# Asking by name for ScalarE's activation table sets in a two-layer diffusion trunk

## Chip, cores and metric

The kernel runs on one core of a Trainium2 chip. The metric is the device time of one execution in microseconds, as the median of several runs. The engines are TensorE (PE, with its weight loads as PEld), VectorE (DVE), ScalarE (ACT), GpSimd (POOL) and SyncE (SP), which issues nearly all transfers.

## The reference

One inference step runs 256 tokens (128 of a prompt, 128 latents) of width 1024 through two layers. Cut to what matters here:

```python
def trunk_layer(x, cond, p, cache):
    ada = jax.nn.silu(cond) @ p['ada_w'] + p['ada_b']
    sh_m, sc_m, g_m, sh_f, sc_f, g_f = jnp.split(ada[:, None, :], 6, axis=-1)
    hm = rms_norm(x, p['norm_mix_w']) * (1.0 + sc_m) + sh_m
    m, st = token_mixer(hm, p, cache)
    x = x + g_m * m
    hf = rms_norm(x, p['norm_ffn_w']) * (1.0 + sc_f) + sh_f
    return x + g_f * hier_moe(hf, p), st
```

`token_mixer` is one input projection, four head groups (gated delta rule, retention, neighbourhood attention, short convolution) and one output projection. Queries and keys are normalised per head, the outputs of the delta rule and of retention too. `hier_moe` sends each token to two of 32 gated-MLP experts. Every normalisation is `x * lax.rsqrt(mean + EPS)`, gates are `silu`, decays and softmax are `exp`, and the delta rule's gate has a `softplus`.

## The kernel before

Both layers are one loop (`Fori`) on each engine, written out by hand in program order; every dependence across engines, and many within one, is a semaphore. An engine runs its instructions strictly in the order written, so a wait holds all that follows on it. The stages of a layer are:

- adaptive shifts and scales by PE from streamed weights, with the first RMS norm beside them (L926 to L949);
- the input projection in 12 units, where ScalarE rounds each weight unit (`unit_high`, L975) and copies results out of PSUM (`copy_unit`, L979), some with a Silu;
- the norm of queries and keys (L1016 to L1021), neighbourhood attention, retention and its head norm (L1062, L1064);
- the delta rule with its triangular inverse by levels (L1068 to L1084) and its gated norm (L1088 to L1093);
- the output projection (PE L753), the second RMS norm (the same lines L939 and L941, called a second time) and the router;
- eight turns of four experts each (PE L815, L826), fed by a ring of transfers that is refilled as PE frees it.

ScalarE has no reciprocal square root here. Each one is a logarithm followed by an exponential, with a semaphore of its own between the two:

```python
go(rstd[:], bank(1 if n == 1 else 5, TOK), ACT.Ln, bias=EPS, scale=1.0 / D_MODEL).then_inc(chain_act, 1)
act.wait_ge(chain_act, links.next())
go(rstd[:], rstd[:], ACT.Exp, scale=-0.5).then_inc(sem["norm_rs"], 1)
```

The names in the rows: `arena` is the working memory of all stages, `ps` is PSUM, `rstd` the RMS norm's factor, `hT` the features by token, `param` a layer's small parameters, `ring` and `ring_all` the slots for streamed weights, `most` the fullest expert's count on which the layer branches.

Of the kernel before, what the change touches and what calls it, by code (L numbers as in the profile page):

```python
# [24 lines left out]
ACT = mybir.ActivationFunctionType  # L25
# [56 lines left out]
def head_landed(l, n):  # L82

    j = n % RING
    return l * (16 * HEAD_SLOTS // RING + 16 * PIECE_DMAS[j] * QUADS) + 16 * (n // RING + 1)
# [12 lines left out]
def in_load(i):  # L98
    return ADA_FIRST + i
# [57 lines left out]
def build_trunk(nc, src, dst):  # L157
    with ExitStack() as ctx:
# [69 lines left out]
        def A(name):  # L228
            return arena[:, ARENA[name]]
# [82 lines left out]
        def bank(b, width=512):  # L312
            return ps[:, b, 0:width]
# [4 lines left out]
        def unit_slot(v):  # L318

            return 1 + v // 3, slice(v % 3 * 2 * P, (v % 3 + 1) * 2 * P)  # L320

        def tiles768(ap, cols):
            return ap.rearrange("p (k n) -> p k n", k=KT)[:, :, cols]

        def proj_bank(u):
            return (u + 2) % 8
# [3 lines left out]
        def rise(layer, name, n):  # L330

            return layer * PER[name] + n
# [16 lines left out]
        def _(sp):  # L349
# [16 lines left out]
            def head_slot(l, i):  # L366
                name, part, width, _, _ = loads[i]
                if name == "w_tok":
                    return src[name][l], width
                if name == "w_out":  # L370
                    return src[name][l][:, part:part + width], width
                return src[name][l, part], width

            def slot_free(l, i):

                if i < HEAD_SLOTS:
                    _, _, _, name, n = loads[i]
                    sp.wait_ge(sem[name], rise(l, name, n))
                else:
                    sp.wait_ge(sem["piece_mm"], rise(l, "piece_mm", i - HEAD_SLOTS + 1))  # L380
# [534 lines left out]
        @block.scalar  # L915
        def _(act):
            go = nc.scalar.activation
            act.wait_ge(cond_in, 16)
            act.wait_ge(cond_zero, 1)
            go(condp[:, :, 2 * (ADA_TILES - 1):2 * ADA_TILES], condT, ACT.Silu).then_inc(cond_e, 1)  # L920
            act.wait_ge(const_in, 32)
            with act.Fori(0, DEPTH) as l:
                links = Links()

                act.wait_ge(sem["layer_done"], rise(l, "layer_done", 1))
                go(norm, xT[:].rearrange("p k t -> p (k t)"), ACT.Square).then_inc(sem["norm_sq"], 1)  # L926

# [39 lines left out]
                def unit_high(v):  # L967

                    i, cols = unit_slot(v)
                    if v % 3 == 0:  # L970
                        n = in_load(i)
                        act.wait_ge(slot_in[n % RING], head_landed(l, n))
                    if v > 1:
                        act.wait_ge(sem["proj_mm"], rise(l, "proj_mm", v + 2))
                    go(pw_hi[v % 2], tiles768(ring[in_load(i) % RING][:], cols), ACT.Copy).then_inc(sem["p_hi"], 1)  # L975

                def copy_unit(u, out, how=ACT.Copy):
                    act.wait_ge(sem["proj_mm"], rise(l, "proj_mm", u + 1))
                    go(out, bank(proj_bank(u)), how).then_inc(sem["proj_act"], 1)  # L979
# [19 lines left out]
                unit_high(5)  # L999
                copy_unit(7, A("natqk")[:, 512:1024])  # L1000
                unit_high(6)
                copy_unit(8, zr, ACT.Silu)
                unit_high(7)
                copy_unit(9, A("retqk")[:, 0:512])
# [4 lines left out]
                unit_high(10)  # L1009
                act.wait_ge(sem["conv_dve"], rise(l, "conv_dve", 1))  # L1010
                go(A("qkv"), A("qkv"), ACT.Silu).then_inc(sem["silu_act"], 1)
                unit_high(11)
                copy_unit(13, A("sx"))

# [94 lines left out]
                def gathered(q):  # L1109

                    act.wait_ge(sem["ga_mm"], rise(l, "ga_mm", 2 * q + 1))
                    go(xg[:, q % 2, 0:4, :].rearrange("p k c -> p (k c)"), bank(5), ACT.Copy).then_inc(sem["ga_act"], 1)
                    act.wait_ge(sem["st_mm"], rise(l, "st_mm", q + 1))
                    go(sel_t[:, q % 2, :], ps[:, 7, TOK:2 * TOK], ACT.Copy).then_inc(sem["st_act"], 1)
# [2 lines left out]
                act.wait_ge(sem["flag"], rise(l, "flag", 1))  # L1117
                fullest = act.value_load(most[0:1, 0:1], min_val=0, max_val=TOK)
                with act.If(fullest < CAP + 1):
                    gathered(0)  # L1120
                    for q in range(QUADS):
                        act.wait_ge(sem["piece_mm"], rise(l, "piece_mm", PIECES * q + 2))
                        go(g_silu, bank(4, FF), ACT.Silu).then_inc(sem["silu"], 1)  # L1123
                        if q < QUADS - 1:
                            gathered(q + 1)
                        act.wait_ge(sem["d_mm"], rise(l, "d_mm", q + 1))
                        if q > 0:
                            act.wait_ge(sem["sc_mm"], rise(l, "sc_mm", q))
                        go(ysb[:, 0:512], bank(5), ACT.Copy).then_inc(sem["y_act"], 1)
# [674 lines left out]
```

## Time and profile before

| | us |
|---|---|
| median of three runs | 1202.91 (1200.58 to 1204.09) |
| span of the profiled execution | 1199.9 |
| PE busy | 915.3 (76%) |
| VectorE busy | 342.2 (29%) |
| ScalarE busy | 240.2 (20%) |
| GpSimd busy | 97.0 (8%) |
| share of PE in the chain that ended last | 45% |
| share of transfers in that chain | 33% |
| share of ScalarE in that chain | 4% |

No device time of the profiled execution is listed apart from its span; the median of the runs is 3.0 us over the span. A busy time is the sum over the instructions of an engine, so it says how full an engine is, not what the end waits for. The chain that ended last is followed back from the last instruction, at each step to what released it: only time on that chain can be won back directly. The granted clock of PE is given as a share of full speed: 1.00 is the level of 2.4 GHz and 0.50 that of 1.2 GHz.

### The profile page before, as it was taken

How to read it: one execution, taken by the hardware profiler on the slowest of the kernel's cores; microseconds unless marked ns; L12 is line 12 of the kernel's file. 1: busy time of each engine (PE TensorE's matmuls, PEld its weight loads, DVE VectorE, ACT ScalarE, POOL GpSimd, SP SyncE). 2: the span in 40 equal slices, each digit the busy share in tenths (PEclk: the TensorE clock that was granted, in tenths of full speed). 3: DMA queues.
4: the chain of work that ended last, by engine and by line, in shares of the span. 5: the costliest groups of instructions: out<-in, count | busy, mean ns of one | idle time of the engine just before them, and what ended most of it. 6: DMA issues, size and time to landing. Idle time of an engine off the chain costs nothing.

```text
span 1199.9 us, 19230 instructions
## 1 busy us (share of the span) xinstructions
PE 915.3 (76%) x8292; PEld 664.5 (55%) x8292; DVE 342.2 (29%) x633; ACT 240.2 (20%) x394; POOL 97.0 (8%) x101
## 2 busy tenths in 40 slices
PE   4489957898878877777666898769889697777775
PEld 3369946788665433333253897658777553333331
DVE  0136552545124000000012555444451410000001
ACT  2325352112122000000022344412130310000000
POOL 0000110414001000000000001123220010000000
PEclk8789977898988988888887899788999798888888
DMA  9935460110093999999996346301003769999996
GB/s 387 429 143 200 155 251 5 38 41 2 10 410 125 410 409 409 409 408 409 416 421 285 146 170 250 145 29 45 10 2 140 281 255 409 409 409 409 409 409 268
DMA packets 56666, 299.03 MB, mean 249 GB/s; under 512 B 2432, under 2 KB 2432, under 8 KB 51840
## 3 DMA queue, kind: packets, MB, share of 16 engines
q1 hardware_dynamic: 56160, 296.67, 61.8%
q8 instruction: 70, 1.15, 0.4%
q0 software_dynamic: 416, 1.05, 0.3%
q14 instruction: 20, 0.16, 0.0%
HBM read 295.61 MB, written 2.10 MB: 248 GB/s over the span
## 4 chain that ended last, share of the span: by engine, by line
PE 45%; DMA 33%; DVE 7%; issue 6%; ACT 4%; SPq 2%; POOL 1%; DVEq 0%; POOLq 0%; ACTq 0%
DMA ring_all<-in_moe 27%; PE ps L815 7%; DMA param<-in_param 5%; PE ps L753 5%; PE ps L512 4%; PE ps L514 4%; PE ps L513 4%; PE ps L607 4%; PE ps L488 3%; PE ps L704 3%; PE ps L793 2%; POOL arena L1634 1%; PE ps L765 1%; SPq L388 1%; PE ps L572 1%
## 5 line engine op out<-in xcount | busy, mean ns | idle before, releaser
L815 PE MATMUL ps<-ring_all,arena 128*32 128x512 f32 x1024 | 159.6, 782 | 98.0 <-DMA ring_all<-in_moe 96.5
L815 PEld LDWEIGHTS ps<-ring_all,arena 128*32 128x32 f32 x1024 | 38.6, 136 | 210.5 <-DMA ring_all<-in_moe 114.0
L512 PE MATMUL ps<-arena_r 128*128 128x256 f32 x384 | 109.9, 286 | 10.4 <-DVE ring_r L1215 10.4
L514 PE MATMUL ps<-arena_r,ring_r 128*128 128x256 f32 x384 | 110.4, 287 | 0.0
L513 PE MATMUL ps<-hT_r,arena_r 128*128 128x256 f32 x384 | 108.6, 283 | 0.0
L1543 DVE TENSOR_TENSOR arena<-ps,arena 128x256 f32<-128x256 f32 x16 | 6.8, 424 | 304.8 <-ACT arena L1123 304.8
L512 PEld LDWEIGHTS ps<-arena_r 128*128 128x128 f32 x384 | 74.3, 194 | 10.6 <-DVE ring_r L1215 10.6
L448 PE MATMUL ps<-ring,condp 128*32 128x128 f32 x1536 | 56.3, 296 | 24.3 <-DMA ring<-in_ada_w 16.4
L514 PEld LDWEIGHTS ps<-arena_r,ring_r 128*128 128x128 f32 x384 | 73.6, 192 | 0.0
L513 PEld LDWEIGHTS ps<-hT_r,arena_r 128*128 128x128 f32 x384 | 73.5, 191 | 0.0
L793 PEld LDWEIGHTS ps<-arena 128*128 128x128 f32 x512 | 62.8, 204 | 16.3 <-issue 16.3
L1215 DVE TENSOR_TENSOR ring_r<-ring,arena_r 128x2048 fp32r<-128x2048 f32 x24 | 54.8, 2290 | 57.4 <-ACT arena_r L975 57.2
L793 PE MATMUL ps<-arena 128*128 128x128 f32 x512 | 65.8, 290 | 4.4 <-DVE arena L1530 4.4
L1634 POOL TENSOR_TENSOR arena<-arena,const 128x512 f32<-128x512 f32 x56 | 60.4, 1094 | 103.0 <-DVE arena L1372 44.9
L826 PE MATMUL ps<-ring_all,arena 128*32 128x512 f32 x512 | 58.7, 595 | 12.5 <-DVE arena L1547 9.5
L1123 ACT ACTIVATE arena<-ps 128x256 f32<-128x256 f32 x16 | 6.1, 383 | 309.0 <-PE ps L815 309.0
L607 PE MATMUL ps<-arena 128*64 128x64 f32 x1664 | 58.9, 228 | 11.9 <-POOL arena L1634 10.6
L753 PE MATMUL ps<-hT,ring 128*128 128x256 f32 x256 | 59.1, 393 | 8.5 <-DVE hT L1434 8.5
L607 PEld LDWEIGHTS ps<-arena 128*64 128x64 f32 x1664 | 53.4, 141 | 18.8 <-issue 8.3
L448 PEld LDWEIGHTS ps<-ring,condp 128*32 128x32 f32 x1536 | 44.5, 119 | 30.9 <-DMA ring<-in_ada_w 16.9
L753 PEld LDWEIGHTS ps<-hT,ring 128*128 128x128 f32 x256 | 50.6, 199 | 17.4 <-DVE hT L1434 10.1
L840 PE MATMUL ps<-arena 128*128 128x256 f32 x256 | 59.5, 386 | 0.0
(286 smaller groups left out, 1156.1 us busy)
## 6 DMA issues: line engine op xcount, KB each, us to landing
ring_all<-in_moe SPq DMA_DIRECT2D x96, 2048.0 KB, 22.4
ring<-in_ada_w SPq DMA_DIRECT2D x16, 3072.0 KB, 11.2
ring<-in_w_feat SPq DMA_DIRECT2D x8, 3072.0 KB, 24.6
ring<-in_w_tok SPq DMA_DIRECT2D x2, 2112.0 KB, 31.1
ring<-in_w_out SPq DMA_DIRECT2D x2, 2048.0 KB, 7.2
ring<-in_w_out SPq DMA_DIRECT2D x4, 1024.0 KB, 4.9
param<-in_param SPq DMA_DIRECT2D x2, 1501.5 KB, 31.8
const<-in_const SPq DMA_DIRECT2D x1, 1899.0 KB, 16.2
```

Source lines behind the costliest of these rows:

```text
L448: last = mm(ps[j:j + 32, bank_in, 0:P], condp[:, k, lead:lead + 32], slot[:, k * 768 + m * P:k * 768 + (m + 1) * P], start=u < 4, stop=u > ...
L512: mm(out, hi, ph_hi[:, k, :], start=k == 0, stop=False)
L513: mm(out, hi, h_lo[:, k, :], start=False, stop=False)
L514: last = mm(out, low[:, k, tile], ph_hi[:, k, :], start=False, stop=k == KT - 1)
L607: last = mm(ps[part, out, h * P + HD * c:h * P + HD * (c + 1)], left[:, h, part], right[:, h, part], start=True, stop=True, tile_position= ...
L753: last = mm(ps[:, f // 2, (f % 2) * TOK:(f % 2 + 1) * TOK], slot[:, at:at + P], hT[:, k, :], start=k == 0, stop=k == KT - 1)
L793: last = mm(ps[:, 5 + half, k * P:(k + 1) * P], ht[:, s, at:at + P], sel_cols[:, s, q * P:(q + 1) * P], start=s == 0, stop=s == 1)
L815: last = mm(ps[rows, 4, :].rearrange("p (w n) -> p w n", w=2), xg[:, q % 2, 4 * i + k, rows], up_gate(i, e, k), start=i + k == 0, stop=i = ...
L826: last = mm(ps[rows, 5 + half, :], act_t[:, kk * P + CAP * e:kk * P + CAP * (e + 1)], down_rows(kk, e, half), start=kk == 0, stop=kk == 1, ...
L840: last = mm(ps[:, f // 2, (f % 2) * TOK:(f % 2 + 1) * TOK], ysb[:, f * P:(f + 1) * P], sel_t[:, q % 2, :], start=q == 0 and f % 2 == 0, st ...
L1215: tt(tiles768(ring_r[in_load(i) % RING][:], cols), tiles768(ring[in_load(i) % RING][:], cols), pw_hi[v % 2], ALU.subtract).then_inc(sem["p ...
L1634: G.tensor_tensor(group(g, 6), group(g, 2), bc(levels[:, g, b, :].unsqueeze(1), HEADS, P), ALU.mult)\
```

## The change

Two helpers on ScalarE name a table set. One is called at the top of each layer and again after the last Silu of the mixer, the other ahead of the first Silu of the projection and at the start of the expert branch.

```diff
@@ -915,6 +915,15 @@
             go = nc.scalar.activation
+            def logs_and_exps():
+                act.preload_act_table_set("natural_log_exp_and_others")
+            def silus():
+                act.preload_act_table(ACT.Silu)
@@ -922,6 +931,7 @@
             with act.Fori(0, DEPTH) as l:
                 links = Links()
+                logs_and_exps()
                 act.wait_ge(sem["layer_done"], rise(l, "layer_done", 1))
@@ -999,6 +1009,7 @@
                 unit_high(6)
+                silus()
                 copy_unit(8, zr, ACT.Silu)
@@ -1009,6 +1020,7 @@
                 go(A("qkv"), A("qkv"), ACT.Silu).then_inc(sem["silu_act"], 1)
+                logs_and_exps()
                 unit_high(11)
@@ -1117,6 +1129,7 @@
                 with act.If(fullest < CAP + 1):
+                    silus()
                     gathered(0)
```

In the built program a layer had 14 loads on ScalarE and now has 4. Every other engine's rows stay as they were. The rows are listed with their line (9 to 13 lines further down in the changed file), what they write and read, and `ISA` or `REGISTER_ALU` for waits and registers.

ScalarE from the square of the gated norm to the first squares of the second RMS norm, before:

```order
L1088 ACTIVATE arena<-arena 128x512
L1091 ACT_TABLE_LOAD
L1091 ACTIVATE arena<-ps 128x512
L1093 ACT_TABLE_LOAD
L1093 ACTIVATE arena<-arena 128x512
L932 ISA
L933 ACTIVATE arena<-xT 128x1024
```

The same place in the changed kernel:

```order
L1100 ACTIVATE arena<-arena 128x512
L1103 ACTIVATE arena<-ps 128x512
L1105 ACTIVATE arena<-arena 128x512
L942 ISA
L943 ACTIVATE arena<-xT 128x1024
```

The loads ahead of the logarithm and between it and the exponential are gone; it is the same at the second RMS norm, at the norm of queries and keys and at the norm of retention.

ScalarE from the convolution's Silu (L1011) to the norm of queries and keys, before:

```order
L1011 ACTIVATE arena<-arena 128x1536
L974 REGISTER_ALU
L975 ACTIVATE arena_r<-ring 128x2048
L978 REGISTER_ALU
L979 ACTIVATE arena<-ps 128x512
L1016 ACT_TABLE_LOAD
L1016 ACTIVATE arena<-ps 128x1024
L1018 ACTIVATE arena<-ps 128x1024
L1020 ACT_TABLE_LOAD
L1020 ACTIVATE arena<-arena 128x512
L1021 ACTIVATE arena<-arena 128x1536
```

The same place in the changed kernel:

```order
L1022 ACTIVATE arena<-arena 128x1536
L921 ACT_TABLE_LOAD
L984 REGISTER_ALU
L985 ACTIVATE arena_r<-ring 128x2048
L988 REGISTER_ALU
L989 ACTIVATE arena<-ps 128x512
L1028 ACTIVATE arena<-ps 128x1024
L1030 ACTIVATE arena<-ps 128x1024
L1032 ACTIVATE arena<-arena 128x512
L1033 ACTIVATE arena<-arena 128x1536
```

One load now stands ahead of the last weight unit, and the two at the norm are gone.

ScalarE at the start of the expert branch, before:

```order
L1118 TENSOR_LOAD most
L1118 ISA x2
L1119 COMPARE_AND_BRANCH
L1111 ISA
L1112 ACTIVATE arena<-ps 128x512
L1114 ACTIVATE arena<-ps 128x256
L1122 ISA
L1123 ACT_TABLE_LOAD
L1123 ACTIVATE arena<-ps 128x256
```

The same place in the changed kernel:

```order
L1130 TENSOR_LOAD most
L1130 ISA x2
L1131 COMPARE_AND_BRANCH
L925 ACT_TABLE_LOAD
L1123 ISA
L1124 ACTIVATE arena<-ps 128x512
L1126 ACTIVATE arena<-ps 128x256
L1135 ISA
L1136 ACTIVATE arena<-ps 128x256
```

The load has moved from just ahead of the first Silu to just behind the branch, ahead of the first two copies.

## Rows read from the trace of the kernel before

**Rows 1.** The chain that ended last: start us, us, engine and work.

```profile
154.33 1.48 ACT arena L1021
...
194.26 1.28 ACT L1064
...
308.40 1.28 ACT L1093
...
346.55 1.28 ACT L941
...
785.10 1.28 ACT L1064
```

**Rows 2.** Timeline of ScalarE: start us, us, line, work, idle before and releaser.

```profile
74.94 0.21 ACT L989 ACTIVATE beta<-state 128x16 f32<-128x16 f32 x1
...
75.19 0.21 ACT L991 ACTIVATE nega<-param 128x8 f32<-128x8 f32 x1
...
151.46 1.03 ACT L1018 ACTIVATE arena<-ps 128x1024 f32<-128x1024 f32 x1
...
153.80 0.63 ACT L1020 ACTIVATE arena<-arena 128x512 f32<-128x512 f32 x1
```

**Rows 3.** Timeline of PE ahead of the delta-rule stage of layer one.

```profile
197.69 0.79 PE L620 MATMUL ps<-const,gdec 128*128 128x128 f32 x2 [4.08 <-DVE hT L1349]
```

**Rows 4.** Timeline of ScalarE, then of PE, at the gated norm.

```profile
307.79 0.60 ACT L1091 ACTIVATE arena<-ps 128x512 f32<-128x512 f32 x1
...
306.53 1.13 PE L739 MATMUL ps<-arena,const 128*128 128x512 f32 x2 [1.18 <-ACT arena L1088]
...
311.89 2.50 PE L753 MATMUL ps<-hT,ring 128*128 128x256 f32 x5 [4.24 <-DVE hT L1434]
```

**Rows 5.** Timeline of PE, then of ScalarE, at the second RMS norm.

```profile
344.88 1.13 PE L464 MATMUL ps<-arena,const 128*128 128x256 f32 x4 [1.02 <-ACT arena L933]
...
346.14 0.38 ACT L939 ACTIVATE rstd<-ps 128x256 f32<-128x256 f32 x1
```

**Rows 6.** Timeline of ScalarE: rows that cover loads, layer one.

```profile
18.61 1.91 ACT L926 ACTIVATE arena<-xT 128x2048 f32<-128x2048 f32 x1 [15.76 <-DMA const<-in_const]
...
28.10 0.42 ACT L941 ACTIVATE rstd<-rstd 128x256 f32<-128x256 f32 x1
...
83.65 0.60 ACT L995 ACTIVATE arena<-ps 128x512 f32<-128x512 f32 x1 [8.25 <-PE ps L514]
...
134.53 1.92 ACT L975 ACTIVATE arena_r<-ring 128x2048 fp32r<-128x2048 f32 x1 [1.88 <-PE ps L514]
...
372.23 0.60 ACT L1112 ACTIVATE arena<-ps 128x512 f32<-128x512 f32 x1 [7.56 <-PE ps L793]
```

**Rows 7.** Timeline of VectorE: the parameters' arrival, and the flag.

```profile
43.11 0.69 DVE L1153 TENSOR_TENSOR param<-param,const 128x512 f32<-128x512 f32 x1 [42.09 <-DMA param<-in_param]
...
366.98 0.15 DVE L1525 CAST most<-state 128x1 int32<-128x1 f32 x1
```

**Rows 8.** Stretches: length, busy by engine (count), granted clock, DMA share, GB/s.

```profile
353.00:375.00 22.00, 17.64 (x92) 17.11 (x92) 10.55 (x40) 3.55 (x8) 5.24 (x4) 0.62 0.33 130
375.00:610.00 235.00, 169.18 (x1150) 78.52 (x1150) 21.52 (x48) 16.34 (x33) 2.01 (x3) 0.90 1.00 400
```

**Rows 9.** Stretches, PE alone: length, busy (count), granted clock, DMA share, GB/s.

```profile
197.69:202.30 4.61, 4.61 (x21) 0.50 0.00 0
311.89:314.94 3.05, 3.05 (x7) 0.50 0.00 0
788.52:792.41 3.89, 3.89 (x18) 0.50 0.00 0
902.48:905.46 2.98, 2.98 (x7) 0.50 0.00 0
271.40:278.00 6.60, 3.49 (x39) 0.70 0.00 1
210.60:214.90 4.30, 2.25 (x18) 1.00 0.00 0
```
## The prediction, as put on record

> **What bounds the kernel now.** I read the chain that ended last first, because a change to ScalarE matters only where ScalarE's work is on it. The chain is mostly PE and transfers, but it runs through ScalarE wherever a normalisation ends: the exponential for queries and keys, and then table loads themselves, ahead of the exponential of retention's norm, of the gated norm and of the second RMS norm [rows 1]. The same loads return in layer two about 590.8 us later (194.26 and 785.10). In the rest of the layer a load on ScalarE can only matter if no wait covers it, so I next read ScalarE's timeline around each load, and the timelines of the engines that wait there [rows 2 to 7]. Last come the stretches: at the end of the router the transfers rest (share 0.33 from 353 to 375 us) and from 375 us on they are full at 400 GB/s until the layer ends [rows 8]. The expert stage is thus bound by transfers, and its transfers start when PE first frees the slots. Whatever makes PE reach the experts earlier moves the whole stage by as much.
>
> **What the change removes.** Fourteen loads a layer become four. Six of the old ones have no full cover. I take them in order of the program.
>
> *Queries and keys (L1020).* The second logarithm ends at 151.46 + 1.03 = 152.49, the exponential starts at 153.80 [rows 2]: 1.31 us for load and hand-over. Without a load between two dependent activations the hand-over is short: L989 ends at 74.94 + 0.21 = 75.15 and L991, which waits for it, starts at 75.19, so 0.04 us [rows 2]. The gain is 1.31 - 0.04 = 1.27 us. Behind it stand the second exponential, which is on the chain [rows 1], the scaling of queries and keys on VectorE, and PE's scores. Nothing else becomes late there first: the chain names only ScalarE.
>
> *Retention's norm (L1064).* The same pair and the same load, on the chain in both layers [rows 1]; 1.27 us. Behind it VectorE writes `hT`, for which PE waits 4.08 us before the delta rule [rows 3]. That wait shrinks to 2.81 us and does not vanish, so all of the gain passes.
>
> *Gated norm (L1091 and L1093).* The load ahead of the logarithm runs beside PE's sum, which ends at 306.53 + 1.13 = 307.66; the logarithm starts at 307.79 [rows 4]. With a hand-over of 0.03 that leaves 0.10 us. The load behind the logarithm is bare and on the chain [rows 1]: 1.27. Together 1.37 us; PE waits 4.24 us for what follows [rows 4], so it passes, and the wait becomes 2.87.
>
> *Second RMS norm (L939 and L941 again).* PE's sum ends at 344.88 + 1.13 = 346.01 and the logarithm starts at 346.14 [rows 5], 0.10 again; the bare load is on the chain [rows 1], 1.27. Together 1.37.
>
> The sum is 4 x 1.27 + 2 x 0.10 = 5.28 us a layer, 10.56 for both.
>
> The trace shows 1.31 us from the end of a logarithm to the start of its exponential [rows 2], and nothing of a switch can lie outside that. The Trainium skill, "ScalarE: Activation LUTs", section "What ACT_TABLE_LOAD costs", gives a switch as a load of about 1283 ns plus a drain of about 1380 ns, some 2.66 us. This trace agrees on the load and shows no room for the drain. By the page, as an estimate, the eight bare loads would give back 21.3 us where the rows give 10.2.
>
> **What costs nothing, and under what cover.** The other eight loads of a layer stand where ScalarE then waits for PE or VectorE; the pair in the softplus is followed by 8.25 us of waiting for PE [rows 6]. Removing them gains nothing. Of the four new loads, the one before the first Silu stands where the build had put one. The other three need cover:
>
> - Top of the layer. In layer one the square waits for the constants (18.61 us), and the load now stands behind that wait, so the square may come 1.28 us later. Its factor was ready at 28.10 + 0.42 = 28.52 us [rows 6], and two loads leave that chain; VectorE needs it only after the parameters landed, at 43.11 + 0.69 = 43.80 [rows 7]. Some 15 us cover it; in layer two the parameters are awaited too.
> - Behind the convolution's Silu. ScalarE waits 1.88 us there before it rounds the last weight unit [rows 6]. A load of 1.28 fits with 0.6 to spare. Behind it are queued the rounding, VectorE's low part and PE's last unit; without the cover it would cost at most 1.28 a layer.
> - Behind the branch. The flag is written at 366.98 + 0.15 = 367.13 [rows 7], and the first copy behind it starts at 372.23 after 7.56 us of idleness [rows 6]. 5.1 us hold the branch and a load of 1.28. Uncovered, the copy, and PE's gate and up products, would come up to 1.28 late.
>
> None of PE's, VectorE's, GpSimd's or SyncE's rows moves, and no transfer is added.
>
> **PE's clock, the one unknown.** Two of the waits above are idle stretches of PE, and PE came back from them at the low level (1.2 GHz): for 4.61 and 3.05 us in layer one, 3.89 and 2.98 in layer two [rows 9]. Dense work at half clock costs half its time, so these stretches cost 2.3 + 1.5 + 1.9 + 1.5 = 7.3 us. The waits become 2.81 and 2.87 us. Their neighbours in this trace lie on both sides: from 210.60 to 214.90 PE was idle 2.05 of 4.30 us and the clock held at 1.00; from 271.40 to 278.00 it was idle 3.11 of 6.60 us, in two pieces, and the mean fell to 0.70 [rows 9]. The bounds are no change and 7.3 us gained. The shortened waits lie nearer to the case that fell, so I count one of four stretches as saved: 1.8 us.
>
> Together 10.6 + 1.8 = 12.4 us. The profiled span of 1199.9 becomes 1187.5; the median of the runs lies 3.0 us over the span, so I expect 1190.5 us.
>
> **The rivals.**
>
> *The clock stays up in all four places.* 10.6 + 7.3 = 17.9 us, 1185.0 us. The stretch that held [rows 9] speaks for it, the one that fell against it.
>
> *The transfers swallow part.* If the experts' first turn waited for its weights, what is won at the second RMS norm (2 x 1.37 = 2.7 us) would be lost: 1193.2, and 1195.0 without the clock's share. Against it: the transfers are at rest before 375 us [rows 8].
>
> *No change.* If the expert stage were paced by a stream that does not begin with PE's work, all would be swallowed: about 1202.9. The same row speaks against it, and the chain runs through the loads [rows 1].
>
> *Slower.* PE's clock falls later in the shortened waits and stays low far into the dense output projection and the delta rule. The nearest long case is 353 to 375 us with a mean of 0.62 [rows 8], so 76% of 22 us, 16.7 us, at the low level. That costs 8.4 us where a stretch now costs 1.8, so 6.5 more at each of four places: 1202.9 - 10.6 + 26 = 1218. It decides once the four cost more than 10.6 + 3.6 us over today's, 3.6 each. Against it: in all four places PE rose again within 4.61 us [rows 9].
>
> *The drain.* If the switch held ScalarE in a way that the 1.31 us do not show, the bare loads would give twice as much, near 1180. The rows leave no place for it.
>
> **How the numbers follow.** Forecast 0.72, clock up everywhere 0.10, partly swallowed 0.09, no change 0.05, slower 0.03, drain 0.01. A difference under 0.3% (3.6 us) can't be told from no change. Faster is 0.92, same 0.05, slower 0.03. The range runs from about the case with the clock up everywhere to the partly swallowed one without the clock's share, 1185.5 to 1195.2, with the 1.8 us that the runs before spread to either side already in it; about 0.15 lies outside.
>
> **What would show it.** ScalarE's busy time falls by 20 x 1.28 = 25.6 us. Each exponential starts 0.04 us behind its logarithm. PE's wait before the delta rule is 2.8 us, and before the output projection 2.9. The experts start 5.3 us earlier in layer one (or more, if the clock helps), and the expert stage keeps its length. The load behind the convolution's Silu ends before PE releases the last unit. The prediction is wrong if a wait of PE grows in place of one that shrank, if the expert stage gets longer by what was won, or if the low stretches after the two shortened waits get longer.

## The result, and the profile after

The changed kernel takes 1183.69 us (median of four runs, 1182.2 to 1183.9), the kernel before on the same chip 1201.74 (1199.74 to 1204.09): a ratio of 0.9842 [0.9828, 0.9856]. That is faster by 18.0 us where 12.4 were forecast, and 1.8 us below the low end of the range. The profiled execution took 1183.86 us with a span of 1181.9.

First the page of the changed kernel: the busy time of each engine, and the shares of the chain that ended last.

```profile
PE 902.2 (76%) x8292; PEld 657.3 (56%) x8292; DVE 342.4 (29%) x633; ACT 214.7 (18%) x374; POOL 97.0 (8%) x101
...
PE 46%; DMA 33%; DVE 7%; issue 6%; ACT 3%; SPq 2%; POOL 2%; DVEq 0%; POOLq 0%; ACTq 0%
```

ScalarE is busy 25.5 us less with 20 instructions fewer, as forecast (25.6). PE has as many instructions as before and is busy 13.1 us less. That hints at its clock, but it does not measure what the clock gave: in the run below with a stand-in at retention's norm alone PE is busy 897.9 us, less than here, and the span is 7.6 us longer.

The four places, in ScalarE's timeline (start us, us, line, work, idle before and releaser; the lines are 10 to 13 higher than before):

```profile
151.62 1.03 ACT L1030 ACTIVATE arena<-ps 128x1024 f32<-128x1024 f32 x1
152.69 0.63 ACT L1032 ACTIVATE arena<-arena 128x512 f32<-128x512 f32 x1
...
191.11 0.60 ACT L1074 ACTIVATE arena<-ps 128x512 f32<-128x512 f32 x1 [7.26 <-PE ps L598]
191.74 0.63 ACT L1076 ACTIVATE arena<-arena 128x512 f32<-128x512 f32 x1
...
301.15 0.60 ACT L1103 ACTIVATE arena<-ps 128x512 f32<-128x512 f32 x1 [1.22 <-PE ps L739]
301.78 0.63 ACT L1105 ACTIVATE arena<-arena 128x512 f32<-128x512 f32 x1
...
338.33 0.38 ACT L949 ACTIVATE rstd<-ps 128x256 f32<-128x256 f32 x1 [1.22 <-PE ps L464]
338.75 0.42 ACT L951 ACTIVATE rstd<-rstd 128x256 f32<-128x256 f32 x1
```

Each second row is the exponential. It starts 0.03 or 0.04 us behind the end of its logarithm (152.65 and 152.69, 191.71 and 191.74), where 1.31 us lay between them before [rows 2]. These are the rows that answer to [rows 1, 2, 4, 5].

Two of the three loads that needed cover, on ScalarE too (the load behind the convolution's Silu runs from 132.83 to 134.11, ahead of the first row here):

```profile
134.69 1.92 ACT L985 ACTIVATE arena_r<-ring 128x2048 fp32r<-128x2048 f32 x1 [0.58 <-PE ps L514]
...
359.66 1.28 ACT L925 ACT_TABLE_LOAD   x1 [4.08 <-DVE most L1538]
...
363.54 0.60 ACT L1124 ACTIVATE arena<-ps 128x512 f32<-128x512 f32 x1 [2.60 <-PE ps L793]
```

Behind the first load ScalarE still waits 0.58 us for PE (0.6 forecast from [rows 6]), and the load behind the branch is followed by 2.60 us of waiting for PE. Neither delays anything. The third, at the top of the layer, ends at 19.64 us in layer one; the norm's factor is ready at 27.93, and VectorE takes it up at 43.60. In layer two it ends at 593.36 and ScalarE then waits 4.25 us for VectorE.

PE's own timeline is where the forecast and the trace part. In the changed kernel, the first matmuls behind the two shortened waits, then the first triangular levels of the delta rule (L678, L704):

```profile
193.87 0.80 PE L620 MATMUL ps<-const,gdec 128*128 128x128 f32 x2 [2.80 <-DVE hT L1362]
...
209.06 3.44 PE L678 MATMUL ps<-const,arena 128*128 128x128 f32 x16 [1.92 <-DVE arena L1385]
...
216.75 3.84 PE L704 MATMUL ps<-arena 128*128 128x128 f32 x32
...
303.98 22.67 PE L753 MATMUL ps<-hT,ring 128*128 128x256 f32 x96 [2.86 <-DVE hT L1447]
```

The same two levels in the kernel before:

```profile
212.53 2.44 PE L678 MATMUL ps<-const,arena 128*128 128x128 f32 x16 [1.92 <-DVE arena L1372]
...
220.73 6.43 PE L704 MATMUL ps<-arena 128*128 128x128 f32 x32
```

The waits are 2.80 and 2.86 us, as worked out (2.81, 2.87). But the 32 matmuls of L704, 23 us behind the first of these waits, take 3.84 us and not 6.43, while L678 takes 3.44 and not 2.44. The granted clock says why. Stretches of the changed kernel (length; busy time and count of PE, weight loads, VectorE, ScalarE, GpSimd; clock; DMA share; GB/s):

```profile
192.39:199.22 6.83, 5.35 (x25) 5.35 (x26) 2.50 (x4) 0.00 (x0) 1.53 (x2) 0.50 0.00 0
...
193.87:199.20 5.33, 5.33 (x25) 5.33 (x26) 1.11 (x2) 0.00 (x0) 1.53 (x2) 0.50 0.00 0
209.53:212.93 3.40, 3.40 (x27) 3.14 (x29) 3.29 (x6) 0.00 (x0) 1.18 (x2) 0.51 0.00 0
303.98:305.03 1.05, 1.05 (x5) 0.95 (x6) 0.00 (x0) 0.00 (x0) 0.00 (x0) 1.00 0.00 0
...
305.00:308.40 3.40, 3.40 (x10) 2.69 (x9) 0.00 (x0) 0.00 (x0) 0.00 (x0) 0.51 0.00 0
...
366.27:600.00 233.73, 164.46 (x1150) 77.38 (x1150) 21.39 (x47) 17.89 (x32) 2.01 (x3) 0.90 1.00 401
...
216.75:220.59 3.84, 3.84 (x40) 3.72 (x40) 2.06 (x3) 0.03 (x1) 0.67 (x1) 1.00 0.29 119
```

And two of the kernel before:

```profile
195.48:202.31 6.83, 4.62 (x21) 4.62 (x22) 2.50 (x4) 0.70 (x2) 1.53 (x2) 0.50 0.00 0
...
219.38:226.21 6.83, 6.83 (x43) 6.30 (x40) 1.54 (x3) 0.60 (x1) 1.49 (x2) 0.50 0.12 50
```

In both kernels PE comes back from the wait before the delta rule at the low level (1.2 GHz), rises, and falls once more within the delta rule. Before, the second fall lay on L704, which is dense work. That was 22 us behind the end of the wait (219.38 and 197.69); now it comes 16 us behind it (209.53 and 193.87), on L678, and lasts 3.4 us where it lasted 6.8. L704 runs at 1.00.

On L678 half clock costs little, because VectorE (3.29 of 3.40 us busy) and GpSimd behind it set the pace. PE's next triangular product, L607, starts 4.67 us behind L678 in both kernels. Before, PE waited 1.22 us for GpSimd ahead of it; now the slower L678 takes up that wait. PE's timeline of the changed kernel:

```profile
213.73 0.69 PE L607 MATMUL ps<-arena 128*64 128x64 f32 x16
```

and of the kernel before:

```profile
217.20 0.69 PE L607 MATMUL ps<-arena 128*64 128x64 f32 x16 [1.22 <-POOL arena L1634]
```

The two low stretches that the forecast had named did not go away: behind the first wait it is 5.33 us where it was 4.61 [rows 9], behind the second 3.40 where it was 3.05. At the first wait the clock fell while PE waited, in both kernels, and stayed low for 6.83 us in both; the shorter wait covers less of it. At the second wait the changed kernel's PE came back at 1.00 and the clock fell 1.05 us later.

The row from 366.27 us on is the expert stage: it begins there and not at 375.38, 9.1 us earlier, and is as full of transfers as before [rows 8].

Where the 18.0 us of span went, from the first matmul of each stage in both traces (us less than before):

| stretch of PE's timeline | layer 1 | layer 2 | forecast per layer |
|---|---|---|---|
| layer's start to the projection's end (L521) | -0.17 | 2.28 | 0 |
| to the scores (L535): queries and keys | 1.27 | 1.27 | 1.27 |
| attention and retention's products (to L590) | 1.43 | 0.55 | 0 |
| to the delta rule (L620): retention's norm | 1.28 | 1.28 | 1.27 |
| delta rule to its second level (L678 again) | 2.76 | 2.55 | the clock's share |
| to the output projection (L753): gated norm | 1.33 | 1.21 | 1.37 |
| to the router (L765): second RMS norm | 1.17 | 1.13 | 1.37 and the clock's share |
| router, to the first expert (L815) | 0.03 | -0.01 | 0 |
| experts to the end | | -1.35 | 0 |

The first row of layer two counts from layer one's first expert; that expert stage, up to its last product (L840), changed by 0.05 us, so the 2.28 lie in layer two's start and projection. From the starts before rounding the sum is 9.12 + 8.91 = 18.03. The forecast's waits are 10.56 of it. Of the other 7.5 the delta rule alone is 5.3, and that part returns in the other profiles with the same wait. The rest lies in stretches that also differ between profiles with equal waits: attention, layer two's start and the last experts. Executions of one and the same kernel differ as well: the kernel before took 1196.26 to 1204.56 us over all its runs here.

### The profile page after: what moved, and what is told of

Its sections match the earlier page's. It is cut to its first block, busy times and chain, and to the rows that moved or that the text cites. A ratio compares the mean times of both kernels' runs of the same rounds, so it can differ in the third digit from the quotient of the medians.

```text
span 1181.9 us, 19212 instructions
## 1 busy us (share of the span) xinstructions
PE 902.2 (76%) x8292; PEld 657.3 (56%) x8292; DVE 342.4 (29%) x633; ACT 214.7 (18%) x374; POOL 97.0 (8%) x101
## 3 DMA queue, kind: packets, MB, share of 16 engines
q0 software_dynamic: 416, 1.05, 0.3%
## 4 chain that ended last, share of the span: by engine, by line
PE 46%; DMA 33%; DVE 7%; issue 6%; ACT 3%; SPq 2%; POOL 2%; DVEq 0%; POOLq 0%; ACTq 0%
DMA ring_all<-in_moe 28%; PE ps L815 6%; DMA param<-in_param 5%; PE ps L753 5%; PE ps L512 4%; PE ps L513 4%; PE ps L514 4%; PE ps L607 4%; PE ps L488 3%; PE ps L704 2%; PE ps L793 2%; SPq L388 1%; POOL arena L1647 1%; PE ps L765 1%; PE ps L728 1%
## 5 line engine op out<-in xcount | busy, mean ns | idle before, releaser
L815 PE MATMUL ps<-ring_all,arena 128*32 128x512 f32 x1024 | 151.0, 745 | 105.7 <-DMA ring_all<-in_moe 104.1
L815 PEld LDWEIGHTS ps<-ring_all,arena 128*32 128x32 f32 x1024 | 35.7, 135 | 212.4 <-DMA ring_all<-in_moe 121.7
L512 PEld LDWEIGHTS ps<-arena_r 128*128 128x128 f32 x384 | 73.8, 192 | 10.6 <-DVE ring_r L1228 10.6
L793 PEld LDWEIGHTS ps<-arena 128*128 128x128 f32 x512 | 61.3, 200 | 15.7 <-issue 15.7
L826 PE MATMUL ps<-ring_all,arena 128*32 128x512 f32 x512 | 58.7, 595 | 14.8 <-DVE arena L1560 9.5
L793 PE MATMUL ps<-arena 128*128 128x128 f32 x512 | 64.3, 286 | 3.7 <-DVE arena L1543 3.7
L607 PE MATMUL ps<-arena 128*64 128x64 f32 x1664 | 58.3, 227 | 9.8 <-POOL arena L1647 8.5
L753 PE MATMUL ps<-hT,ring 128*128 128x256 f32 x256 | 59.5, 396 | 5.7 <-DVE hT L1447 5.7
L607 PEld LDWEIGHTS ps<-arena 128*64 128x64 f32 x1664 | 52.9, 140 | 16.8 <-issue 9.2
L840 PE MATMUL ps<-arena 128*128 128x256 f32 x256 | 59.5, 386 | 0.0
L753 PEld LDWEIGHTS ps<-hT,ring 128*128 128x128 f32 x256 | 50.8, 199 | 14.9 <-DVE hT L1447 7.4
```

Of the source, the lines that this page charges most:

```text
L512: mm(out, hi, ph_hi[:, k, :], start=k == 0, stop=False)
L607: last = mm(ps[part, out, h * P + HD * c:h * P + HD * (c + 1)], left[:, h, part], right[:, h, part], start=True, stop=True, tile_position= ...
L753: last = mm(ps[:, f // 2, (f % 2) * TOK:(f % 2 + 1) * TOK], slot[:, at:at + P], hT[:, k, :], start=k == 0, stop=k == KT - 1)
L793: last = mm(ps[:, 5 + half, k * P:(k + 1) * P], ht[:, s, at:at + P], sel_cols[:, s, q * P:(q + 1) * P], start=s == 0, stop=s == 1)
L815: last = mm(ps[rows, 4, :].rearrange("p (w n) -> p w n", w=2), xg[:, q % 2, 4 * i + k, rows], up_gate(i, e, k), start=i + k == 0, stop=i = ...
L826: last = mm(ps[rows, 5 + half, :], act_t[:, kk * P + CAP * e:kk * P + CAP * (e + 1)], down_rows(kk, e, half), start=kk == 0, stop=kk == 1, ...
```

## The experiments

Theory A: the change acts through the lengths of four waits and nothing else: 10.6 us in the waits themselves, and the rest because PE's clock, with a shorter wait ahead, falls at another place. Rival B: a load holds ScalarE beyond its own time (the drain). Rival C: the gain comes of fewer loads and instructions, wherever they stand. Later, rival D: the stages got quicker for a cause that is not the clock.

All kernels are the changed kernel with edits. The stand-ins copy a tile of ScalarE onto itself, so they change only time. The fills are matmuls whose results nothing reads: they go to a PSUM bank that the stage behind the wait overwrites. The ratios are to the kernel before on the same chip, whose median was 1200.18 to 1203.14 us on the chips of these runs, so times of different chips are compared only roughly.

| kernel | median us | ratio to before |
|---|---|---|
| changed | 1183.69 | 0.9842 [0.9828, 0.9856] |
| stand-ins in four places | 1201.31 | 1.0012 [0.9996, 1.0028] |
| stand-in at queries and keys | 1190.94 | 0.9912 [0.9884, 0.994] |
| stand-in at retention's norm, two copies | 1191.38 | 0.9921 [0.9892, 0.995] |
| stand-ins at gated and second RMS norm | 1188.99 | 0.9904 [0.9874, 0.9934] |
| at retention's norm, one copy | 1187.09 | 0.9872 [0.9846, 0.9898] |
| at retention's norm, three copies | 1190.77 | 0.9902 [0.9878, 0.9927] |
| fill before the delta rule | 1183.99 | 0.9845 [0.9822, 0.9869] |
| fills before output projection and router | 1174.54 | 0.9783 [0.9755, 0.9811] |
| fills in five waits | 1166.1 | 0.9704 [0.9678, 0.973] |
| four stand-ins, fill before the delta rule | 1196.69 | 0.997 [0.9957, 0.9984] |
| four stand-ins, fills in five waits | 1188.54 | 0.9893 [0.9863, 0.9922] |
| four stand-ins, three fills longer | 1171.59 | 0.9749 [0.9713, 0.9785] |

**The lost time put back without loads.** The edit of the first, between each logarithm's hand-over and its exponential:

```diff
+                def stand_in(t, times):
+                    for _ in range(times):
+                        go(t, t, ACT.Copy).then_inc(chain_act, 1)
+                        act.wait_ge(chain_act, links.next())
...
+                    if n == 2:
+                        stand_in(rstd[:], 3)
...
+                stand_in(norm[:, 0:1310], 1)
...
+                stand_in(qx[:].rearrange("p d j c -> p (d j c)"), 2)
...
+                stand_in(t, 2)
```

> The changed kernel, with copies in place of about 1.3 us between logarithm and exponential at all four places where a load stood bare (queries and keys, retention's norm, gated norm, second RMS norm), and no load. Theory A, the gain is the loads' time on the path and what the shift does to PE's clock: the schedule of before returns, about 1201 us (1199 to 1204), with the long low stretch of the clock in the delta rule's first level again, where the 32 matmuls of L704 take over 6 us. Rival, the loads cost more than their place on the path (a drain, a fetch): at least 5 us stay won, under 1197. Rival C, the gain outside the waits comes from fewer instructions and not from the shift: about 1194, with L704 at 3.8 us.

Measured 1201.31 us. At retention's norm the two copies take 1.29 us, in ScalarE's timeline of this kernel:

```profile
193.44 0.60 ACT L1083 ACTIVATE arena<-ps 128x512 f32<-128x512 f32 x1 [7.26 <-PE ps L598]
194.07 1.29 ACT L941 ACTIVATE arena<-arena 128x512 f32<-128x512 f32 x2
195.39 0.63 ACT L1086 ACTIVATE arena<-arena 128x512 f32<-128x512 f32 x1
```

and further on in PE's timeline L704 is slow again, though no load stands in the four places (layer one; 6.44 us in layer two):

```profile
220.56 6.17 PE L704 MATMUL ps<-arena 128*128 128x128 f32 x32
```

So the whole gain, the 10.6 us and the rest, hangs on the length of the four waits. Nothing that these times could show is left for a drain or for fewer loads: rivals B and C fall.

**One place at a time.** The same helper with only the call at queries and keys, only the one at retention's norm, or only the last two.

> The changed kernel with the stand-in of 1.3 us at queries and keys alone. By the waits alone 1183.7 + 2 x 1.27 = 1186.2 us. If PE's clock depends on where work lies against a fixed beat of the chip, all that follows in a layer moves by 1.27 us and the time differs from 1186.2 by more than 1 us, either way, with the difference in low stretches of the clock; if the clock follows the length of the waits alone, attention loses a little and the delta rule is as in the changed kernel.

> The changed kernel with the stand-in at retention's norm alone, so that PE's wait before the delta rule is 4.08 us again and not 2.80. By the waits alone 1186.2 us. If the length of this wait decides the clock in the delta rule, the low stretch over L704 returns and the time is 1189 to 1192; if the beat decides, either may come.

> The changed kernel with the stand-ins at the gated norm and at the second RMS norm, behind the delta rule of each layer. By the waits alone 1183.7 + 4 x 1.27 = 1188.8 us. The delta rule of layer one can't differ from the changed kernel's (3.8 us for L704), whatever the theory; that of layer two can, if the beat of the clock matters and not the waits in the layer.

The last two places are plain: 1188.99 is 5.3 us over the changed kernel, and PE's waits there grew by 1.32 and 1.34 us a layer, 5.3 in all; the delta rule is as in the changed kernel. The other two cost more than their waits. At queries and keys 7.3 us were lost where the waits hold 2.7: the stretch from the scores (L535) to L590 grew by 1.41 us in layer one and 1.23 in layer two, the output projection by 0.6 in both, and the stretches up to L521 differ by 1.5 and 1.3, one longer and one shorter. That the longer wait caused this in either layer is not shown. Over all kernels without fills in attention that stretch takes 27.3 to 29.0 us; with the short wait 28.5 us or more came in 3 layers of 14, with the long one in 5 of 8, and the means are 27.7 and 28.5. At retention's norm 7.7 were lost, 2.6 in the waits. Behind it the stretch from L620 to L678 shrank by 0.57 and 0.69 us, and the one over L704 grew by 3.11 and 3.10, 2.5 us a layer net. The three losses add up to 20.2 us, more than the 17.6 of all four together. Stretches that differ between executions with equal waits are large enough for these 2.6 us; no run separates that from steps that fall on the same piece of work.

**The length at retention's norm.** One copy and three in place of two.

```diff
-                stand_in(qx[:].rearrange("p d j c -> p (d j c)"), 2)
+                stand_in(qx[:].rearrange("p d j c -> p (d j c)"), 1)
```

> The changed kernel with half the stand-in at retention's norm (one copy, some 0.66 us), so that PE waits about 3.5 us before the delta rule. If the time grew evenly with the wait, half of the 7.7 us measured with 1.3 us: 1187.5. If PE's clock makes a step (its fall comes at either of two places of the delta rule), it is one or the other: about 1185.0 with the 32 matmuls of the first level (L704) at 3.8 us, or about 1190 with them over 6 us.

> The changed kernel with three copies at retention's norm (some 1.97 us), so that PE waits about 4.8 us before the delta rule. Even growth: 1195.2. A step already taken at 1.3 us: 1191.4 + 1.3 = 1192.7. A clock that falls and rises by where the work lies: the low stretch over L704 may have moved on, and the time be under that of 1.3 us in spite of the longer wait.

One copy (0.66 us) gave 1187.09. By the time alone that is the even growth of the expectation (1187.5), for it lies between the two values of the step (1185.0 and 1190). The trace decides for the step. PE's timeline of this kernel, layer one, then layer two:

```profile
208.88 2.44 PE L678 MATMUL ps<-const,arena 128*128 128x128 f32 x16 [1.92 <-DVE arena L1392]
...
217.10 6.42 PE L704 MATMUL ps<-arena 128*128 128x128 f32 x32
...
792.46 3.68 PE L678 MATMUL ps<-const,arena 128*128 128x128 f32 x16 [1.92 <-DVE arena L1392]
...
800.15 3.84 PE L704 MATMUL ps<-arena 128*128 128x128 f32 x32
```

The wait before the delta rule is 3.46 us in both layers. In layer one the second fall lands on L704, in layer two on L678. In both layers of all fourteen profiles one of the two is slow and the other quick: L678 takes 2.44 us and L704 5.9 to 6.5, or L678 takes 3.0 to 3.7 and L704 3.84. In all of them L607 starts 4.67 to 4.79 us behind L678, so only the slow L704 costs time. The price is a step of about 3 us, not a slope.

In the kernels without a fill in this wait, its length decides: at 2.80 us L704 is quick in all eight layers (the changed kernel, the stand-in at queries and keys, those at the two late places, the fills in the two late places), at 4.08 to 4.78 us it is slow in all eight (the kernel before, four stand-ins, two and three copies here), and at 3.46 it is one of each. Three copies (1.97 us) gave 1190.77, not slower than two: the wait costs 0.66 us a layer more, and the stretches behind it win back 0.5.

**The clock held up by work.** Useless matmuls in PE's wait, nothing else changed:

```diff
+                def fill(b, times):
+                    for _ in range(times):
+                        mm(bank(b), ident, const[:, CONST["levels"].start:CONST["levels"].start + 512], start=True, stop=True)
...
+                fill(5, 2)
                 pe.wait_ge(sem["ret_out"], rise(l, "ret_out", 1))
```

> The changed kernel with two matmuls without use (512 columns each, some 2 us in all) in PE's wait before the delta rule, whose results nothing reads. If PE's low clock after that wait costs time, it no longer falls there and the 4.6 us to 5.3 us at the low level save up to 2.6 us a layer, so 1178.5 to 1183; if VectorE and GpSimd set the pace of that stage, the time stays at 1183.7 though the low stretch is gone. A later fall over L704 would give 5 us back.

The stretch right behind the wait is 2.54 and 2.58 us shorter: held there, the clock stays up. The time did not move (1183.99). In the profiled execution the later fall came back onto L704 in layer two (3.07 us), and layer one's start and projection were 2.9 us slower and its attention 1.5, though nothing ahead of them differs from the changed kernel. The same fill was then put into five waits: before the scores (2), in the wait for the softmax (4), before the delta rule (2), the output projection (2) and the router (5).

> The changed kernel with such matmuls without use in five waits of PE a layer (before the scores, in the softmax of neighbourhood attention, before the delta rule, before the output projection, before the router). If the low stretches behind these waits are on the path: attention some 4 us, delta rule 2.6, output projection 1.5, router up to 3.5 a layer, less what other engines hold, so 1165 to 1175. If the clock costs nothing there: 1183.7, or more where a fill outlasts its wait.

1166.1 us, 17.6 less than the changed kernel: as much again as the change itself gave, and the fastest version here. Against the changed kernel, the stretch from the scores to the softmax's transposes is shorter by 1.68 us, the one behind the delta rule's wait by 2.5, the output projection by 1.7 and the router by 3.8, in both layers alike. Longer are the stretch from L793 to the first expert (0.9 us in both), and L704 in layer one (2.98), which the second fall found there. Then the two late places alone:

> The changed kernel with useless matmuls in two waits only: before the output projection and before the router. In the run with five waits these stretches were shorter by 1.68 and 3.85 us a layer, and the one behind them longer by 0.87: 4.7 us a layer, 9.3 in all, so about 1174 if the places act apart. If the clock at one place depends on what was done tens of microseconds earlier, the sum differs by steps of 1 to 3 us at places that were not touched (the 32 matmuls of the delta rule above all).

1174.54, as expected. L704 did not move, nor did the delta rule.

**Long waits and fills together.** All four stand-ins, with the fill before the delta rule, then with all five fills.

> The changed kernel with the stand-ins in all four places (copies of the lost length, no loads, as in the run with 1201.3 us) and two useless 512-column matmuls in PE's wait before the delta rule. The waits are then as long as in the kernel before; only PE's clock behind one of them can differ. If the delta rule's loss is a clock that the long wait brought down, the low stretch right behind the wait goes (about 2.6 us a layer, as the fill did beside the short wait) and the one over the 32 matmuls further on too (3.1 us a layer): 1201.3 - 11.4 = about 1190. If only the first goes, because the second fall has nothing to do with what PE did in the wait: 1196. If the loss is not of the clock, the fill gives nothing: 1201.

> The stand-ins in all four places and the useless matmuls in all five waits of PE. The waits cost their 10.6 us again. If the rest of the change's gain (about 7.5 us) was the clock and nothing else, a kernel whose clock is held up by matmuls in the waits should lose 10.6 us alone to the stand-ins: 1166.1 + 10.6 = about 1177. If that rest has another cause, the stand-ins cost all of 17.9 us here too: 1184.

The first gave 1196.69, a gain of 4.6 us over the stand-ins alone and not 11.4 (on another chip, where the kernel before takes 1200.18 us and not 1201.63). The time is that of the second case offered, but its profiled execution (1193.86; the other nine runs reach from 1194.24 to 1197.44) is not: the stretch behind the wait is only 0.3 to 0.6 us shorter than with stand-ins alone, and it is L704 that is quick, in both layers. The second gave 1188.54, outside both theories. Their rows say what the expectation overlooked: a fill of fixed length, in a wait that is 1.3 us longer, leaves a longer bare gap. PE's timeline with fills in five waits, without stand-ins (L456 is the fill; L628 opens the delta rule, L762 the output projection, L775 the router):

```profile
187.13 1.88 PE L456 MATMUL ps<-const 128*128 128x512 f32 x4
190.09 0.49 PE L628 MATMUL ps<-const,gdec 128*128 128x128 f32 x2 [1.08 <-DVE hT L1372]
...
300.33 20.99 PE L762 MATMUL ps<-hT,ring 128*128 128x256 f32 x96 [1.14 <-DVE hT L1457]
...
338.65 3.93 PE L775 MATMUL ps<-param,hT 128*128 128x36 f32 x32 [1.39 <-DVE hT L1209]
```

The same with stand-ins in four places:

```profile
189.05 1.88 PE L456 MATMUL ps<-const 128*128 128x512 f32 x4
193.33 0.49 PE L628 MATMUL ps<-const,gdec 128*128 128x128 f32 x2 [2.40 <-DVE hT L1383]
...
306.93 22.52 PE L762 MATMUL ps<-hT,ring 128*128 128x256 f32 x96 [2.47 <-DVE hT L1468]
...
348.12 7.01 PE L775 MATMUL ps<-param,hT 128*128 128x36 f32 x32 [2.73 <-DVE hT L1220]
```

With bare gaps of 1.08, 1.14 and 1.39 us the stages run quick; with 2.40, 2.47 and 2.73 the output projection takes 22.52 us and not 20.99, and the router's first product 7.01 and not 3.93. The last kernel lengthens these three fills until the gaps are as short as before, and leaves the stand-ins in:

```diff
-                fill(5, 2)
+                fill(5, 3, 1)
...
-                fill(6, 2)
+                fill(6, 3, 1)
...
-                fill(7, 5)
+                fill(7, 6, 1)
```

The new third argument counts matmuls of 256 columns.

> As the run with stand-ins in all four places and fills in five waits (1188.5 us), but the fills before the delta rule, the output projection and the router are longer by one and a half matmuls, 1.4 us, so that the bare gap behind them is about as long as it was without the stand-ins (near 1.0, 1.1 and 1.3 us in place of 2.40, 2.47 and 2.73). If it is the bare gap that brings the clock down, the three stretches behind the fills are back at 1.00 and the delta rule, the output projection and the router win 1.6, 1.6 and 3.1 us a layer: 1188.5 - 12.7 = about 1176, and what remains over 1166.1 is the stand-ins' own 10.6. If the clock falls because the waits are long as a whole, or for a cause that the fills do not touch, the time stays near 1188.

PE's timeline of this kernel, the same places:

```profile
189.32 3.17 PE L456 MATMUL ps<-const 128*128 128x512 f32 x8
193.60 0.49 PE L628 MATMUL ps<-const,gdec 128*128 128x128 f32 x2 [1.11 <-DVE hT L1383]
...
303.10 20.99 PE L762 MATMUL ps<-hT,ring 128*128 128x256 f32 x96 [1.17 <-DVE hT L1468]
...
342.76 5.43 PE L775 MATMUL ps<-param,hT 128*128 128x36 f32 x32 [1.44 <-DVE hT L1220]
```

1171.59 us, with the waits as long as in the kernel before. The delta rule's opening and the output projection are back at full clock, the router partly in layer one (5.43 us). It is 17.0 us under the last and 4.4 under the expectation. L704 is quick again in both layers (3.1 us each), which the expectation had not counted; the router of layer one gave less than it had. Over the five fills without stand-ins lie 5.5 us, where the waits alone cost 10.6: attention (1.3 and 3.7 us) and L704 of layer one (3.0) are quicker here.

This kernel has every long wait of the kernel before and takes 30.3 us less. Rival D falls: the same stages become slow and quick with nothing changed but what PE does while it waits.

## Why the prediction was wrong, point by point

- *Four waits, 10.56 us.* Right: the exponentials start where forecast, retention's norm and queries and keys give 1.27 or 1.28 a layer, and the stand-ins take back the whole gain, that part included. At the two late places the table's 1.33 and 1.17 hold the 1.37 less what a longer low stretch took.
- *Cover for the new loads, and ScalarE's busy time.* Right, 0.58 us of slack for 0.6 and 25.5 us for 25.6.
- *The expert stage moves as a whole.* Right in layer one (9.1 us, 233.73 us of full transfers behind it). In layer two the experts, to the end, take 1.35 us longer (235.49 and 234.14). The cause is open, but the change alone does not bring it: with the stand-in at retention's norm alone, whose experts and last waits are the changed kernel's, they take 234.15.
- *No drain.* Right. Copies of 1.29 us in place of a load give the time of before (1201.31 and 1201.63 on the same chip), so at these four places a switch costs its load. The Trainium skill, "ScalarE: Activation LUTs", section "What ACT_TABLE_LOAD costs", gives 2.66 us for every switch; these runs do not agree.
- *"PE's clock, the one unknown", 1.8 us.* This is the step that failed. It looked only at the low stretches right behind two shortened waits and asked how many would vanish. None vanished, they even grew (4.61 to 5.33 us and 3.05 to 3.40; in layer two 3.89 to 5.46 and 2.98 to 3.41, where the low level behind the 3.89 in fact ran on to 4.29), which the prediction had listed as a sign of being wrong. The clock's gain that the runs reproduce, 5.3 us of the 7.5 that came beyond the waits, lies in the delta rule 23 us behind the wait, where a later fall moved from dense work (L704) to work that VectorE paces (L678). The bound of 7.3 us that it had for this term was a bound on the wrong stretches, and that it is near the 7.5 is chance. For the same reason the rival with the clock up in all four places, 1185.0 us, came closest in time with a mechanism that did not happen.
- *From span to time, 3.0 us.* Too large: the changed kernel's median lies 1.8 us over the span of its profile. Of the 6.8 us by which 1190.5 missed, 1.2 come from here and 5.6 from the span.
- *The wait at queries and keys.* The prediction counted no clock there. Attention behind it gave 1.43 and 0.55 us in the profiles; over the runs it is 0.8 us a layer quicker with the short wait on average, and either value comes with either wait.

What this change moved beyond its waits is 7.5 of 1202 us, 0.6%, but the low clock costs this kernel more: keeping PE busy in five waits was worth 17.6 of 1183.7 us, 1.5%. The Trainium skill, "TensorE: Matmul & The Clock Gate", section "What's actually happening", puts the ramp, the rise to full clock as matmuls begin, below 1% of a typical kernel's span for modelling. No run here measures that one rise; the 1.5% comes from many falls and rises inside a kernel.

What stays open: why the second fall lands on L678 or on L704 when the wait ahead is the same (the two layers of the one-copy run, and the kernels with a fill in that wait, where bare gaps of 1.08 to 1.11 us gave a quick L704 in four layers and a slow one in two), and why the start of layer two and its projection were 2.3 us quicker in the profiled execution of the changed kernel. Kernels with equal waits differ there by more than a microsecond: with four stand-ins layer one's projection was 1.4 us slower than in the kernel before and layer two's 1.2 us quicker.

## What to carry to other kernels

A wait that gets shorter or longer on the engine that feeds PE is worth its length, and then what PE's clock does, which can lie further on (23 us here, a step of 3 us a layer); look for every low stretch between the wait and the next long one, and ask which of them stands over dense work. Give such a change a range that holds the step at each place, and read each place in more than one execution, since a single profile also holds differences that the change did not make. Where PE waits between stages of dense work, matmuls that nobody reads can be worth more than the wait: size them to what is left of the wait. Before the delta rule a fill that left 2.4 us bare won 0.3 to 0.6 us in the stretch behind it, where one that left 1.1 won 2.5.

## What the runs showed of the hardware

- Behind bare gaps of 1.1 to 1.4 us before the delta rule, the output projection and the router, PE resumed its work at full clock in layer one of both kernels with such gaps. At the delta rule's opening and in the output projection the clock stayed up; in the router it fell 3.4 us later in one kernel and 1.7 us later in the other. Behind gaps of 2.4 to 2.9 us it fell in the gap or within 1.1 us behind it. But the length of the gap does not decide alone: behind the same 3.03 us at the softmax, and the same fill, twelve matmuls took 2.82 us in one kernel and 1.53 in another. PE's timeline with five fills without stand-ins:

```profile
172.06 2.82 PE L566 MATMUL ps<-const,arena 128*128 128x128 f32 x12 [3.03 <-DVE arena L1331]
```

and with stand-ins and longer fills:

```profile
175.53 1.53 PE L566 MATMUL ps<-const,arena 128*128 128x128 f32 x12 [3.03 <-DVE arena L1342]
```

- A fall of the clock does not need a long gap just ahead of it: the low stretch over L678 and the one over L704 came in the middle of matmuls, behind gaps of 1.0 to 1.9 us between short pieces of work.
